# Matrix-vector products with the weights as the stationary side and one moving column

### Which function is being tuned?

```python
def first_block(x, c, ada_w, ada_b, ...):
    mod = jax.nn.silu(c) @ ada_w[l] + ada_b[l]          # (1, 1024) @ (1024, 6144)
    sh_mix, sc_mix, gt_mix, sh_ffn, sc_ffn, gt_ffn = jnp.split(mod, 6, axis=-1)
    u = modulate(rmsnorm(x, norm_mix_g[l]), sh_mix, sc_mix)
    p = u @ w_in[l]
    # convolution branch, RWKV branch, w_out, top-k of 16384 experts, gather and sum of 128 experts a token
...
def second_block(x, c, w_mod, b_mod, ...):
    mod = jax.nn.silu(c) @ w_mod[l] + b_mod[l]          # (1, 1024) @ (1024, 6144)
    # two attentions, output projection, gated feed-forward
```

### Which lines change?

For every slot and each of its four groups of 128 output channels, the 128 x 128 weight block becomes the stationary side and the vector's block of 128 x 1 the moving side; eight products add up into one PSUM column. Row buffer, ScalarE's copies and the flips go. TensorE waits for its own last product of a slot and then frees the slot itself.

```diff
@@ -220,41 +220,21 @@
 
         GV = [(0, SLOTS[n][0] + i) for n in ("ada", "ada2", "ada3") for i in range(SLOTS[n][1])]
         GV += [(1, SLOTS["mod2"][0] + i) for i in range(12)]
-        gv_row, gv_out, gv_col = sem("gv_row"), sem("gv_out"), sem("gv_col")
-        mrow = area(ARENA - 512, 512)
-
-        def pe_mod_row(pe, q):
-            which, n = GV[q]
-            wait_slot(pe, n)
-            if q >= 2:
-                pe.wait_ge(gv_out, q - 1)
-            for k in range(KT):
-                ins = pe.matmul(psum[5 + q % 2][0:1, :], csil[:, which, k:k + 1], slot(n)[:, k, :],
-                                start=(k == 0), stop=(k == KT - 1))
-            ins.then_inc(gv_row, 1)
-
-        def pe_mod_cols(pe, q):
-            pe.wait_ge(gv_out, q + 1)
-            for m in range(4):
-                col = 4 * (q % 12) + m
-                ins = pe.matmul(psum[7][:, col:col + 1], mrow[0:1, m * P:(m + 1) * P], ones[0:1, 0:1],
-                                start=True, stop=True)
-            ins.then_inc(gv_col, 1)
-
-        def act_mod_row(act, q):
-            act.wait_ge(gv_row, q + 1)
-            act.sem_inc(slot_used[GV[q][1] % RING], 1)
-            if q:
-                act.wait_ge(gv_col, q)
-            act.copy(mrow[0:1, :], psum[5 + q % 2][0:1, :]).then_inc(gv_out, 1)
+        gv_col = sem("gv_col")
 
         def pe_mod(pe, first, last):
 
             for q in range(first, last):
-                pe_mod_row(pe, q)
-                if q > first:
-                    pe_mod_cols(pe, q - 1)
-            pe_mod_cols(pe, last - 1)
+                which, n = GV[q]
+                wait_slot(pe, n)
+                for m in range(4):
+                    col = 4 * (q % 12) + m
+                    for k in range(KT):
+                        ins = pe.matmul(psum[7][:, col:col + 1], slot(n)[:, k, m * P:(m + 1) * P],
+                                        csil[:, which, k:k + 1], start=(k == 0), stop=(k == KT - 1))
+                ins.then_inc(gv_col, 1)
+                pe.wait_ge(gv_col, q + 1)
+                pe.sem_inc(slot_used[n % RING], 1)
...
-                for q in range(4):
-                    act_mod_row(act, q)
...
-                pe_mod_row(pe, 6)
+                pe_mod(pe, 6, 7)
...
-                pe_mod_cols(pe, 6)
-                pe_mod_row(pe, 7)
+                pe_mod(pe, 7, 8)
...
-                pe_mod_cols(pe, 7)
                 pe_mod(pe, 8, 12)
...
-                for q in range(12, 24):
-                    if q == 16:
-                        act.wait_ge(tk_best, 1)
-                        act.activation(prob[:, 0], best0[:, 0], ACT.Exp).then_inc(tk_exp, 1)
-                    act_mod_row(act, q)
+                act.wait_ge(tk_best, 1)
+                act.activation(prob[:, 0], best0[:, 0], ACT.Exp).then_inc(tk_exp, 1)
```

More of the change, by code:

```diff
@@ L523, in _ @@
                 act.activation(mixT[:, 0:CT, :], mixT[:, 0:CT, :], ACT.Silu).then_inc(seq_a, 1)
-                for q in (4, 5):
-                    act_mod_row(act, q)
             @block.vector
@@ L673, in _ @@
                              ).then_inc(rw["gout"], 1)
-                act_mod_row(act, 6)
                 act.wait_ge(rw["ssmax"], 1)
@@ L686, in _ @@
                                        ACT.Exp, scale=float(sign)).then_inc(rw["D"], 1)
-                act_mod_row(act, 7)
-                act_mod_row(act, 8)
                 act.wait_ge(rw["kap"], CT)
@@ L696, in _ @@
                     act.copy(BDb[s, :, :, hh, :], bS[s])
-                for q in (9, 10, 11):
-                    act_mod_row(act, q)
             @block.tensor
```

### What does the profiler show before the change?

How to read it: one execution, slowest core, us unless ns; L and a number is a source line. 1 busy time by engine, 2 the same in 40 slices (tenths; PEclk the granted TensorE clock), 3 DMA queues, 4 the chain that set the end, 5 groups by cost and what they waited for, 6 DMA issues and landing times. The chain is left out here.

```text
span 1768.1 us, 19672 instructions
## 1 busy us (share of the span) xinstructions
PE 1464.0 (83%) x6770; PEld 930.1 (53%) x6770; DVE 1011.5 (57%) x2262; ACT 396.2 (22%) x830; POOL 270.2 (15%) x329
## 2 busy tenths in 40 slices
PE   5797979876999777777787777777699977979988
PEld 1584348866952222222222222222379766879988
DVE  0385547675569756666666666666443277655542
ACT  0512400004500011111110000000443345354431
POOL 0001110000000143333343333343000000000000
PEclk9898989988999999999999999999899989989999
DMA  8345620002357699999999999999224502534543
GB/s 329 123 159 190 232 101 1 1 1 96 109 225 263 257 422 422 422 422 422 422 422 422 422 422 422 422 421 422 122 103 184 191 1 95 191 104 187 188 166 144
DMA packets 48167, 427.45 MB, mean 242 GB/s; under 512 B 5344, under 2 KB 5472, under 8 KB 5600
## 3 DMA queue, kind: packets, MB, share of 16 engines
q0 software_dynamic: 36864, 268.45, 36.5%
q1 hardware_dynamic: 11232, 158.03, 23.9%
HBM read 425.41 MB, written 1.05 MB: 241 GB/s over the span
## 5 line engine op out<-in xcount | busy, mean ns | idle before, releaser
L1328 PE MATMUL bank<-arena 128*128 128x512 f32 x1024 | 505.1, 619 | 137.5 <-DVE arena L1291 137.5
L1302 DVE CUSTOM_DVE_ANT_0 arena<-arena 128x1024 f32<-128x1024 f32 x256 | 313.6, 1225 | 252.2 <-DMA arena<-experts_in,arena 250.9
L1328 PEld LDWEIGHTS bank<-arena 128*128 128x128 f32 x1024 | 175.7, 190 | 466.9 <-DVE arena L1291 334.9
L448 PE MATMUL bank<-rounded,rounded 128*128 128x256 f32 x1136 | 329.4, 290 | 61.6 <-DVE rounded L411 53.5
L450 PE MATMUL bank<-rounded,ring_r 128*128 128x256 f32 x1136 | 327.0, 288 | 0.0
L449 PE MATMUL bank<-rounded,rounded 128*128 128x256 f32 x1136 | 325.6, 287 | 0.0
L1277 POOL DMA_INDIRECT arena<-experts_in,arena x256 | 242.8, 948 | 335.7 <-PE bank L1328 302.5
L425 DVE TENSOR_TENSOR ring_r<-ring,rounded 128x1024 fp32r<-128x1024 f32 (+2 forms) x136 | 171.1, 1269 | 189.5 <-ACT rounded L420 189.5
L448 PEld LDWEIGHTS bank<-rounded,rounded 128*128 128x128 f32 x1136 | 221.9, 195 | 64.8 <-issue 37.8
L449 PEld LDWEIGHTS bank<-rounded,rounded 128*128 128x128 f32 x1136 | 223.1, 196 | 0.5 <-issue 0.5
L450 PEld LDWEIGHTS bank<-rounded,ring_r 128*128 128x128 f32 x1136 | 222.6, 196 | 0.0
(11 more groups left out here) (246 smaller groups left out, 1103.6 us busy)
## 6 DMA issues: line engine op xcount, KB each, us to landing
ring<-slots_in SPq DMA_DIRECT2D x74, 2048.0 KB, 7.7
arena<-experts_in,arena POOLq DMA_INDIRECT x256, 12.9
xT<-xT_in SPq DMA_DIRECT2D x1, 1024.0 KB, 15.4
out_dram<-xT SPq DMA_DIRECT2D x1, 1024.0 KB, 3.9
con<-consts_in SPq DMA_DIRECT2D x1, 552.0 KB, 13.4
vec<-vecs_in SPq DMA_DIRECT2D x1, 167.0 KB, 2.3
```

The costliest lines, as they stand in the source:

```text
L448: pe.matmul(dst, hi[:, k, :], xh, start=(k == 0), stop=False)
L1302: dve.tensor_tensor_reduce(dump, rows[:, q % GRING, 0:D], utok[:, tt, :], 1.0, 0.0, ALU.mult, ALU.add, hdot[:, q:q + 1]).then_inc(dotted, 1)
L1328: ins = pe.matmul(psum[2 * tt + h][:, :], diag[:, q % DIAGS, :], rows[:, q % GRING, D + 512 * h:D + 512 * h + 512], start=False, stop=Fals ...
```

### How fast was the old version?

| what | us |
|---|---|
| three runs | 1770.84, 1771.37, 1773.85 (median 1771.37) |
| span of the profiled execution | 1768.1 |
| row products (L232), TensorE busy | 171.2 (384 records for 192 instructions) |
| flips (L240), TensorE busy | 25.1 (192 records for 96 instructions) |
| first stretch, slots 0 to 3, on TensorE | 18.36 to 52.98 |
| second stretch, slots 4 and 5 | 153.46 to 171.23 |
| third stretch, slots 6 to 11, with two other groups of products | 181.02 to 233.56 |
| top-k stage, slots 12 and 13 | 503.54 to 520.12 |
| top-k stage, slots 14 to 23 | 524.54 to 604.61 |
| VectorE waiting for TensorE at the end of the first stretch | 51.9 |
| at the end of the second | 12.5 |
| at and after the end of the third | 37.2 |
| at the end of the top-k stage | 0 |

### What was predicted before the run?

TensorE was taken to bound the kernel wherever the modulation is computed; its four stretches, +22, +10, +37 and +70 us, made +139 us on the path, giving 1910 us, range 1882 to 1932 us.

### Faster or slower?

The kernel now needs 7.0% more time.

The changed kernel takes 1896.42 us (median of four, 1888.50 to 1903.08) against 1771.11 us before (the three runs above and a fourth): a ratio of 1.0702, interval 1.0670 to 1.0734. It is slower by 125 us. The profiled execution is the longest of the four, 1903.1 us, with a span of 1901.3 us.

A forecast was written before the change was run, and what follows sets the result against it.

The forecast's parts named there:

- The spacing of the loads: Weight loads in the new modulation products: 0.214 us apart at the lower clock, 64 loads making 13.7 us a slot.
- The stretches: TensorE's four modulation parts: slots 0-3 +22 us, 4-5 +10, 6-11 +37, top-k stage +70, all on the path.
- The lower level for nearly the whole of every stretch: All modulation slots: granted clock at 0.50 (1.2 GHz) nearly throughout, loads 0.214 us apart, 14.1 us a slot.
- the wait at its end: End of each modulation slot: emptying and refilling TensorE at the new wait costs about 0.4 us, an estimate.
- the two other groups of products: Between slots 6 to 11: TensorE's other products, counted at 4.9 us.
- The transfers, hidden before, stay hidden: Transfers across the kernel: they remain hidden after the change, so no time was added for them.
- The other side: All modulation slots: clock stays at 1.00, 7.7 us a slot, kernel about 1764 us; faster by over 0.2% given 6%.

### Why was the prediction right?

It forecast 1910 us in a range of 1882 to 1932; 1896.42 us was measured, slower by 125 us where 139 us had been forecast. TensorE computes the modulation in four stretches of its program, 24 slots of weights in all; a slot is now 64 weight loads of 128 x 128 with one column behind each.

**The main cause.** TensorE's granted clock falls to 0.50 (1.2 GHz) in streams of weight loads with one column behind each, although the engine hardly pauses (7.89 of 8.00 us busy at 0.50). At that level a slot takes 13.93 us, against 7.93 us in the row form. At 1.00 the same loads make it about 7.5 us: with the moving vector repeated over 128 columns, and loads, order and waits unchanged, every slot but the first took that and the kernel 1759.51 us. So the 125 us are the clock's, not the loads', and at the upper level the new form gains 0.6% (0.9937, interval 0.9917 to 0.9957). That the columns act through the clock is shown by a further pair: with 64 equal columns the first four slots took 56.0 us, and 29.7 us when only ten wide products had been put ahead of them. Why few columns bring the lower level, no run shows.

**The spacing of the loads was right.** It was taken from products with eight columns elsewhere in the kernel, whose loads had gone from 0.114 to 0.214 us as the clock fell. The new loads follow each other at about 0.11 and 0.213 us, and 64 of them cost 13.6 us where 13.7 had been forecast. That those few products showed the price at both levels, with the granted clock beside it, is what made the forecast possible; their mean (4.86 us for 32, 0.152 us) is a price between the two.

**The stretches lie on the path, as forecast.** The forecast gave them 22, 10, 37 and 70 us; 21.0, 6.7, 35.5 and 61.0 us were measured in the profiled execution. With the row form put back in the top-k stage alone the kernel took 1834.54 us, 62 us less, and VectorE waited for nothing at that stage's end.

**Where the sum was off.** The stretches were put at 139 us and took 124 us. "The lower level for nearly the whole of every stretch" was the term sized too large: the first slot behind other, wider products often ran in part at 1.00 before the clock fell. Slot 4, slot 6 and slot 14 took 10.55, 11.04 and 10.78 us instead of 13.78, slots 12 and 13 together 23.49 instead of 27.71. In the second stretch that makes 3.2 of the 3.8 us by which its term was too large, in the top-k stage 3.0 + 4.2 = 7.2 of 9. The rest there is the slot itself, 13.93 us where 14.1 had been forecast; the wait at its end was put at 0.4 us and costs 0.32. In the third stretch the slots came out 4.5 us shorter than forecast, but 3 us of it were lost again: the forecast carried over 4.9 us for the two other groups of products, and at the lower clock they took 7.9 with their waits (3.75 us a group instead of 1.99).

What went the other way is 9 us outside the stretches in this execution, the longest of four; the forecast had nothing there, so part of the closeness is two errors of opposite sign. 2.4 us of them lie between the stretches. 1.5 us lie right behind the last, and for these the traces point to a cause: the slot freed last now starts its 2 MB transfer beside the gather of the experts, and VectorE begins on the first expert 8.3 us after its transfer was issued instead of 5.7 (8.6 in the second execution of the changed kernel, 5.5 to 5.7 in the four kernels whose stage ends with VectorE again). "The transfers, hidden before, stay hidden" held but for this. The last 5 us arise in the second block, whose instructions did not change; the other kernels' traces differ there from the one before by up to 3.5 us, and the cause stays open.

**The other side did not come about, but was priced rightly.** If the clock stayed at 1.00 the forecast was 1764 us. With 128 columns it stayed there but for the first slot, and the kernel took 1759.51 us: the top-k stage's last slot then ends at 585.49 us in the trace, 11 us before VectorE needs it, so all the gain comes from the first three stretches, the last of which ends at 222.41 us instead of 233.56.

In the third stretch TensorE was busy 7.89 of 8.00 us at a granted clock of 0.50, and the same stream with 128 columns a load stood at 1.00 and took 7.5 us a slot. The Trainium skill (TensorE: Matmul & The Clock Gate, What's actually happening) ties the level to how busy the engine has been and gives the upper one for a busy engine. By that rule a stream without gaps would stand at 2.4 GHz. The trace does not agree, and the measurement decides here.

### What carries over to other kernels?

Before making weights the stationary side of a matrix-vector product, look in the trace for products of few columns, and read both the spacing of their loads and the granted clock beside it: here a slot of 64 loads took 7.5 us at 2.4 GHz and 13.9 us at 1.2 GHz, and 7.9 us was the price to beat. Where such a stream is on the path, a repeated moving operand can pay although it computes nothing new: at the upper level a slot took 7.5 us with 64 equal columns and with 128, and the 128 took 137 us off the changed kernel. Ask of each stretch at what level it is entered, which other products run at the level it leaves, and who waits at its end.

### What was not expected of the hardware?

With 64 columns behind each load, every stretch in the two profiles kept the level at which it was entered. Entered low, four slots took 56.0 us and the loads stayed at 333 ns to the end; entered behind ten products of 512 columns, the same four took 29.7 us. The second stretch of that kernel was entered at a granted clock of 0.50 and stayed there, the third was entered at 1.00 and stayed there. The times of such kernels then jump by about a stretch: 1783.3 to 1801.5 us without the ten products and 1759.2 to 1777.3 us with them, where the kernel before spread over 1767.9 to 1775.4 us beside them. In each the profiled execution is the longest, with the second stretch at 13.9 us a slot; that the shorter ones had that stretch at the upper level fits their times roughly (2 x 6.4 us) but was not profiled. With one column, the clock was seen to fall in the second, third and last stretch, at points that differ between executions, which is part of why the changed kernel's times spread over 14.6 us: 4.6 us of the 11 between its two profiled executions.
